# Sample attention of a two-layer decoder step: queries stationary in four column tiles, pages moving, softmax along rows

## The chip, the cores and the metric

The kernel runs as one program on one core of a Trainium2 chip. The metric is device time in microseconds: 3088.49 us is the median of three runs of the kernel before, which lie between 3087.31 and 3088.53. One execution was profiled. Its own time was 3086.54 us, and the span from its first to its last instruction 3084.9 us.

The engines are named as the profile names them: PE is TensorE (PEld its weight loads), DVE VectorE, ACT ScalarE, POOL GpSimd, SP SyncE, which here only issues DMAs. A PE matmul keeps one operand in the array (stationary) and streams the other through it (moving), and writes to PSUM, which has eight banks of 512 f32 columns.

## The reference, cut to what matters

Two layers run over 512 prompt tokens and 8 sample sequences of 4 tokens each. Each layer is a feed-forward half step, a mixer (a recurrent group beside an attention group) and a second feed-forward half step. The change lies in the attention of the sample tokens. For each of them an indexer scores all 2052 keys, the best 256 are chosen, and the softmax runs over those alone:

```python
def select_keys(qi, wi, ki, q_pos, n_sel):
    dots = jnp.einsum('bthd,bsd->bths', qi, ki).astype(F32) * (IDX_DIM ** -0.5)
    score = jnp.einsum('bths,bth->bts', jax.nn.relu(dots), wi.astype(F32) * (IDX_HEADS ** -0.5))
    causal = jnp.arange(ki.shape[1])[None, :] <= q_pos[:, None]
    score = jnp.where(causal[None], score, -jnp.inf)
    _, idx = lax.top_k(score, n_sel)
    ...
def sparse_attend(q, k_sel, v_sel, valid):
    ...
    s = jnp.einsum('btkgd,btskd->btkgs', qg, k_sel).astype(F32) * (HEAD_DIM ** -0.5)
    s = jnp.where(valid[:, :, None, None, :], s, -jnp.inf)
    p = jax.nn.softmax(s, axis=-1).astype(v_sel.dtype)
    o = jnp.einsum('btkgs,btskd->btkgd', p, v_sel)
```

The past keys and values lie in pages of 128 rows, 16 pages for each sequence, found through a page table. There are 8 heads over 2 key heads of width 64, and 4 indexer heads of width 64. The prompt tokens have the same indexer and attention over their own 512 keys, with 128 chosen. All of it is f32.

## The kernel before, in words

The program is written by hand for five engines. Each engine runs its own list in order, and semaphores join them. An outer loop runs over the two layers. In each, the attention stage has this order.

1. **Pages of keys.** A key page and its indexer page are one block of 128 partitions by 192 columns (96 KB): 128 columns of keys (both key heads, 64 rows each) and 64 columns of indexer keys. `kpage[0]` and `kpage[1]` hold 16 pages each. In the kernel before a buffer holds the 16 pages of one sequence, so that a round of both buffers, called `pair`, covers two sequences, and four rounds all eight. Half of the pages are issued by SP and half by POOL. A page costs its queue a read of the page number from memory and one DMA. A buffer is refilled when PE signals `kp_used`.
2. **Page products (`page_products`, L717 to L728).** For every page PE makes two products with the page stationary: the indexer dots (L725, 16 moving columns for each half of the page, 32 in all) and the attention scores (L727, 32 moving columns: 8 heads by 4 tokens). Keys lie along partitions in the result. Round 0 runs ahead of the prompt's indexer, rounds 1 to 3 behind it.
3. **What reads them.** DVE applies relu and the head weights to the dots (`page_index`, L1414) and sums over heads (L1418). ACT copies the scores to `sT` (L1016).
4. **The prompt's indexer.** Twelve products called DOTS (L747) go from PE through an ACT relu (L1026) to a DVE accumulation (L1471, L1476). Then DVE picks the prompt's best 128 keys in 16 rounds of `top_rounds`: three MAX8 (L1491) and three MATCH_REPLACE8 (L1494) in each. In the kernel before, 15 of the 16 rounds stand in the DVE loop over rounds 1 to 3 of the pages, between the two halves of `page_index`.
5. **The prompt loop.** 32 unrolled steps (L1553 on DVE, the loop behind `scores(0)` on PE), one for each block of 128 tokens and head, make the prompt's attention. Beside it DVE and PE find the sample's 256th largest score by bits (L1522, L792), and PE multiplies the chunks of the `ada` weights of this layer's rest (L617). POOL loads the value pages meanwhile, 128 for the layer.
6. **The tail.** DVE makes the sample's mask `scS` (L1593, signal `topk_done`). PE transposes it (L846), DVE adds it to `sT` (L1604), takes the maximum over keys on its own partition (L1609, 7.43 us), POOL the maximum over partitions (L1121). DVE subtracts (L1613), ACT takes the exponential (L1070), PE multiplies with the value pages (L858, probabilities stationary in four column tiles of 32), DVE sums for the denominator (L1617), PE spreads that sum (L864) and transposes the outputs (L867), DVE divides (L1631, L1636). Then ACT and DVE split `y` into a high and a low part (L1078, L1623), and PE starts the output product (L606).

The signals between these steps carry the order. `q_ready` lets the DOTS start, `scT_pe` lets DVE take the sample's scores over, `scS_ready` starts the prompt loop, `topk_done` the tail, `y_parts` the output product.

## Time and profile before

| what | value |
|---|---|
| median of three runs | 3088.49 us |
| profiled execution, its own time | 3086.54 us |
| its span | 3084.9 us |
| PE busy | 2733.8 us, 89% |
| DVE busy | 1231.9 us, 40% |
| ACT busy | 772.9 us, 25% |
| POOL busy | 210.7 us, 7% |
| mean granted PE clock | 0.832 of full speed |

The chain that ended last (the profile follows it back from the last instruction, at each step to what released it) lies on PE for 84% of the span, on DVE for 6%, and "issue" is 4% (waits for nothing that the profile shows). Most of that is the large products of L606. The page loop has 4.3% (L727) and 2.7% (L725) of it, the tail's pieces under 1% each. A busy share says how long an engine was occupied, not that it set the pace: in the stage of the change that has to be read from who waits for whom. The granted clock in a row is a share of full speed: 1.00 is 2.4 GHz, 0.50 is 1.2 GHz, and a value between them is a stretch with some of each.

### The profile page before, as it was taken

To read this page: it belongs to the slowest core of one execution; us is meant where nothing else is said; L and a number is where in the kernel's file an instruction comes from. 1 tells how busy PE (TensorE), PEld (TensorE's weight loads), DVE (VectorE), ACT (ScalarE), POOL (GpSimd) and SP (SyncE) were. 2 spreads that over 40 slices of the span, in tenths; PEclk is the share of its full clock that TensorE was granted. 3 is DMA by queue.
4 is the path that set the end of the run, shared out by engine and by line. 5 is a ranking of instruction groups with operands and counts; after the bars stand their busy time and mean duration, and the time that the engine had idled before them with its cause. 6 is when DMAs were issued, how large, how long until landed. Compare 5 with 4: busy or idle time off the path is not lost.

```text
span 3084.9 us, 57841 instructions
## 1 busy us (share of the span) xinstructions
PE 2733.8 (89%) x21296; PEld 2532.1 (82%) x21296; DVE 1231.9 (40%) x2098; ACT 772.9 (25%) x1076; POOL 210.7 (7%) x395
## 2 busy tenths in 40 slices
PE   5999897987799579999979998979887987799997
PEld 4999796975677569999969997969766767699997
DVE  3333124364643553332243331243656444533312
ACT  2333023231022233332223330232200212333221
POOL 0000001001333000000000000010013320000000
PEclk9999798985555789999969997989755558899998
DMA  6223633212364112222242326233124531133232
GB/s 205 85 86 88 189 87 96 74 37 59 105 176 131 35 55 84 87 87 75 86 144 88 88 85 191 82 89 83 43 58 128 159 105 55 49 88 88 71 90 66
DMA packets 513919, 291.40 MB, mean 94 GB/s; under 512 B 20545, under 2 KB 506594, under 8 KB 513410
## 3 DMA queue, kind: packets, MB, share of 16 engines
q1 hardware_dynamic: 499330, 260.28, 28.9%
q0 software_dynamic: 14464, 29.53, 3.4%
q8 instruction: 69, 1.13, 0.1%
q14 instruction: 56, 0.46, 0.0%
HBM read 285.98 MB, written 3.77 MB: 94 GB/s over the span
## 4 chain that ended last, share of the span: by engine, by line
PE 84%; DVE 6%; issue 4%; DMA 2%; ACT 2%; SPq 0%; DVEq 0%; POOLq 0%; POOL 0%; ACTq 0%
PE ps L606 62%; PE ps L727 4%; PE ps L617 3%; PE ps L774 3%; PE ps L725 3%; PE ps L801 2%; PE ps L626 2%; DMA sb_wslot<-w_ada 2%; PE ps L784 2%; PE ps L589 1%; DVE sb_x L1201 1%; ACT sb_h L903 1%; PE ps L747 1%; DVE sb_h L1195 1%; DVE sb_proj L1609 0%
## 5 line engine op out<-in xcount | busy, mean ns | idle before, releaser
L606 PE MATMUL ps<-sb_h_lo,sb_w_hi 128*128 128x272 f32 x3360 | 696.8, 289 | 0.0
L913 ACT ACTIVATE sb_w_hi<-sb_wslot 128x1024 fp32r<-128x1024 f32 (+2 forms) x322 | 332.9, 1036 | 1442.1 <-PE ps L606 1311.2
L1152 DVE TENSOR_TENSOR sb_w_lo_ffn<-sb_wslot,sb_w_hi 128x1024 fp32r<-128x1024 f32 (+1 forms) x272 | 324.2, 1194 | 777.1 <-ACT sb_w_hi L913 776.6
L606 PE MATMUL ps<-sb_h_hi,sb_w_hi 128*128 128x272 f32 x2816 | 585.9, 289 | 31.2 <-DVE sb_h_lo L1179 31.2
L606 PE MATMUL ps<-sb_h_hi,sb_w_lo_ffn 128*128 128x272 f32 x2816 | 585.3, 289 | 0.0
L606 PEld LDWEIGHTS ps<-sb_h_lo,sb_w_hi 128*128 128x128 f32 x3360 | 531.8, 190 | 0.0
L606 PEld LDWEIGHTS ps<-sb_h_hi,sb_w_hi 128*128 128x128 f32 x2816 | 445.9, 189 | 32.3 <-issue 32.3
L606 PEld LDWEIGHTS ps<-sb_h_hi,sb_w_lo_ffn 128*128 128x128 f32 x2816 | 442.0, 190 | 0.0
L606 PE MATMUL ps<-sb_act_hi,sb_w_hi 128*128 128x272 f32 x1408 | 294.1, 290 | 11.1 <-DVE sb_w_lo_ffn L1152 11.1
L606 PE MATMUL ps<-sb_act_lo,sb_w_hi 128*128 128x272 f32 x1408 | 293.1, 290 | 0.0
L606 PE MATMUL ps<-sb_act_hi,sb_w_lo_ffn 128*128 128x272 f32 x1408 | 292.9, 289 | 0.0
L606 PEld LDWEIGHTS ps<-sb_act_hi,sb_w_hi 128*128 128x128 f32 x1408 | 222.6, 190 | 11.7 <-DVE sb_w_lo_ffn L1152 11.7
L606 PEld LDWEIGHTS ps<-sb_act_lo,sb_w_hi 128*128 128x128 f32 x1408 | 222.6, 190 | 0.0
L606 PEld LDWEIGHTS ps<-sb_act_hi,sb_w_lo_ffn 128*128 128x128 f32 x1408 | 222.2, 190 | 0.0
L617 PE MATMUL ps<-sb_wslot,sb_cT 128*32 128x128 f32 x2304 | 143.6, 407 | 64.7 <-DMA sb_wslot<-w_ada 59.6
L458 POOL DMA_DIRECT2D sb_down<-key_pages x128 | 69.0, 539 | 1921.9 <-issue 1921.9
L1219 DVE SCALAR_TENSOR_TENSOR sb_tsil<-sb_tsil,ps 128x544 f32<-128x544 f32 x88 | 63.5, 721 | 275.5 <-PE ps L606 275.5
L617 PEld LDWEIGHTS ps<-sb_wslot,sb_cT 128*32 128x32 f32 x2304 | 87.2, 157 | 96.3 <-DMA sb_wslot<-w_ada 77.7
L727 PE MATMUL ps<-sb_arena,sb_down 128*128 (+1 forms) x512 | 160.8, 407 | 0.0
L727 PEld LDWEIGHTS ps<-sb_arena,sb_down 128*128 128x128 f32 x512 | 126.5, 308 | 16.1
L1152 DVE TENSOR_TENSOR sb_w_lo_mid<-sb_wslot,sb_w_hi 128x1024 fp32r<-128x1024 f32 (+1 forms) x50 | 59.9, 1205 | 178.6 <-ACT sb_w_hi L913 178.6
L606 PE MATMUL ps<-sb_h_hi_mid,sb_w_hi 128*128 128x272 f32 x544 | 116.6, 296 | 15.6 <-DVE sb_h_lo L1179 15.6
(246 smaller groups left out, 3101.1 us busy)
## 6 DMA issues: line engine op xcount, KB each, us to landing
sb_wslot<-ffn_w_gu SPq DMA_DIRECT2D x176, 512.0 KB, 3.7
sb_wslot<-w_ada SPq DMA_DIRECT2D x144, 512.0 KB, 4.4
sb_wslot<-ffn_w_down SPq DMA_DIRECT2D x64, 512.0 KB, 3.9
sb_wslot<-w_in SPq DMA_DIRECT2D x32, 512.0 KB, 3.8
sb_wslot<-ffn_w_down SPq DMA_DIRECT2D x32, 384.0 KB, 3.3
sb_down<-key_pages POOLq DMA_DIRECT2D x128, 96.0 KB, 2.2
sb_down<-key_pages SPq DMA_DIRECT2D x128, 96.0 KB, 2.0
sb_wslot<-w_out SPq DMA_DIRECT2D x16, 512.0 KB, 4.1
```

What stands on the lines that cost most here:

```text
L458: eng.dma_start(dst.rearrange("p a n -> p (a n)"), src).then_inc(full.sem, 16)
L606: last = mm(ps[:, 2 * pair + b, 0:TH], weights, moving[:, kc, b * TH:(b + 1) * TH], start=first, stop=final)
L617: last = mm(ps[g * CW:(g + 1) * CW, bank, i * P:(i + 1) * P], cT[:, kc, :], wslot[i][:, kc, :], start=(kc < P // CW), stop=(kc >= DC - P / ...
L626: last = mm(ps[:, bank, m * NC_:(m + 1) * NC_], modT[:, m, :], parts_sum, start=True, stop=True)
L725: mm(ps[0:HD, 4 + i, j * 32:(j + 1) * 32], kpage[i][:, j, P:KREC], qiS[:, bass.ds(pair * 2 + i, 1), :, :].rearrange("p a e c -> p (a e c)" ...
L727: last = mm(ps[:, 6 + i, j * 32:(j + 1) * 32], kpage[i][:, j, 0:P], qS[:, bass.ds(pair * 2 + i, 1), :].rearrange("p a c -> p (a c)"), star ...
L774: mm(ps[:, 4 + n % 2, 0:(i + 1) * P], proj[half * HD:(half + 1) * HD, QQ + hd // 2, i * P:(i + 1) * P], head_keys(half, hd // (HEADS // NK ...
L784: last = nc.tensor.transpose(ps[:, 6 + n % 2, j * P:(j + 1) * P], prob[n % 2][:, j * P:(j + 1) * P], ident)
L801: last = mm(ps[:, 2 + i % 2, hd * HD:(hd + 1) * HD], probT[n % 2][:, j * P:(j + 1) * P], vtok[:, j, kv * HD:(kv + 1) * HD], start=(j == 0) ...
L913: act_fn(w_hi[s][:, 0:rows, 0:cols], wslot[i][:, 0:rows, 0:cols], ACT.Copy).then_inc(w_hi_done.sem, 1)
L1152: v.tensor_tensor(w_lo[s][:, 0:rows, 0:cols], wslot[i][:, 0:rows, 0:cols], w_hi[s][:, 0:rows, 0:cols].bitcast(F32), ALU.subtract).then_inc ...
L1219: v.scalar_tensor_tensor(tok2(tsil[:, i, :]), tok2(tsil[:, i, :]), 0.5, halves(2 * i + 1), ALU.mult, ALU.mult).then_inc(act_raw.sem, 1)
```

## The change

The page products are turned round. A buffer now holds four pages of each of four sequences (`kpage[i][:, q, k]`: sequence `4*i+q`, page `4*c+k` of chunk `c`). The queries are stationary, 32 columns for each sequence, and the four sequences take the four column tiles of 32. The pages move: 256 columns for the indexer, 512 for the scores. A row of the result is then a query, and keys lie along the row. ACT reads both results, with relu for the indexer (`chunk_read`). PE makes the sum over heads itself, with stationary weights `head_sum` that DVE forms once (`chunk_sums`). The tail works along rows: PE spreads the mask over the heads (`spread_mask`), DVE adds it and takes the row maximum in one instruction (`masked_chunk`), ACT takes the exponential with the row sum beside it, PE transposes the probabilities back (L904), DVE and ACT copy them out, and the products with the values are as before. The POOL reduction and the DVE passes over 4352 columns go. SP takes 10 of 16 pages of a buffer and POOL 6, and both issue all four rounds ahead of their other DMAs of that place.

```diff
-        KEYS_SP = 8
+        KEYS_SP = 10
...
                 key_loads(sp, True, l, 0)
+                with sp.Fori(1, CHUNKS) as pair:
+                    key_loads(sp, True, l, pair)
 
                 sp.wait_ge(rope_done.sem, rope_done.at(l, 8))
...
+                def page_products(c, i):
+                    pe.wait_ge(kp_full[i].sem, kp_full[i].at(l, c * KEYS_SP + KEYS_SP))
+                    pe.wait_ge(kp_full_pool[i].sem, kp_full_pool[i].at(l, (c + 1) * (PAGES - KEYS_SP)))
+                    pe.wait_ge(id_read.sem, id_read.at(l, c * 2 + (i + 1 - 2)))
+                    hold(pe, passed[1], ks_read.sem, ks_read.at(l, c * 2 + (i + 1 - 2)))
+                    for q in range(Q4):
+                        mm(ps[q * CW:(q + 1) * CW, 4 + i, 0:2 * P].rearrange("p (k n) -> p k n", k=4),
+                           qiS[:, i * Q4 + q, :, :].rearrange("p e c -> p (e c)"), kpage[i][:, q, :, P:KREC],
+                           start=True, stop=True)
+                    for q in range(Q4):
+                        last = mm(ps[q * CW:(q + 1) * CW, 6 + i, :].rearrange("p (k n) -> p k n", k=4),
+                                  qS[:, i * Q4 + q, :], kpage[i][:, q, :, 0:P], start=True, stop=True)
+                    last.then_inc(kp_used[i].sem, 1)
+                def chunk_sums(c):
+                    pe.wait_ge(id_read.sem, id_read.at(l, 2 * c + 2))
+                    out = ps[c * CW:(c + 1) * CW, 2, :].rearrange("p (k e n) -> p e k n", k=4, e=2)
+                    for e in range(2):
+                        for i in range(2):
+                            last = mm(out[:, e], head_sum[:, i, e, :], relu[:, i, :].rearrange("p (k n) -> p k n", k=4),
+                                      start=(i == 0), stop=(i == 1))
...
+                pe.wait_ge(wh_ready.sem, wh_ready.at(l, 1))
+                chunk_sums(0)
+                for i in range(2):
+                    page_products(1, i)
+                chunk_sums(1)
+                page_products(2, 0)
 
                 pe.wait_ge(q_ready.sem, q_ready.at(l, 1))
...
+                page_products(2, 1)
+                chunk_sums(2)
+                for i in range(2):
+                    page_products(3, i)
+                chunk_sums(3)
...
-                with st.loop(NSEQ // 2 - 1, 6 * in_loop, start=1) as pair:
-                    for i in range(2):
-                        n = in_loop * (i + 1) // 2 - in_loop * i // 2
-                        page_index(pair, i, between=lambda: top_rounds(n))
-                top_rounds(ROUNDS - in_loop * (NSEQ // 2 - 1))
+                top_rounds(SEL_P // 8)
...
+                def spread_mask(i, c, bank):
+                    g = slice(c * CW, (c + 1) * CW)
+                    mm(ps[:, bank, :], row_heads[g, i, :], scS[g, 0:SPAN - NS], start=True, stop=True)\
+                        .then_inc(mask_pe.sem, 1)
...
+                for n in range(2 * CHUNKS):
+                    i, c = divmod(n, CHUNKS)
+                    if c == 0:
+                        hold(pe, passed[1], exp_s.sem, exp_s.at(l, i + 1))
+                    if n == 3:
+                        pe.wait_ge(mask_read.sem, mask_read.at(l, 2 * CHUNKS + 2))
...
+                        last = nc.tensor.transpose(ps[:, bank, k * P:(k + 1) * P],
+                                                   sS[:, i, c * 4 * P + k * P:c * 4 * P + (k + 1) * P], ident)
...
+                def chunk_read(c, i):
+                    sc.wait_ge(kp_used[i].sem, kp_used[i].at(l, c + 1))
+                    if c:
+                        sc.wait_ge(chunk_sum.sem, chunk_sum.at(l, c))
+                    act_fn(relu[:, i, :], ps[:, 4 + i, 0:2 * P], ACT.Relu).then_inc(id_read.sem, 1)
+                    act_fn(sS[:, i, c * 4 * P:(c + 1) * 4 * P], ps[:, 6 + i, :], ACT.Copy).then_inc(ks_read.sem, 1)
...
+                for i in range(2):
+                    sc.wait_ge(max_done.sem, max_done.at(l, i + 1))
+                    act_fn(sS[:, i, 0:SK], sS[:, i, 0:SK], ACT.Exp, bias=least[:, i:i + 1], scale=HD ** -0.5,
+                           accum_out=den_s[:, i:i + 1]).then_inc(exp_s.sem, 1)
...
-                hold(pool, passed[2], max_in.sem, max_in.at(l, 1))
-                nc.gpsimd.partition_all_reduce(mxa, mx, P, RMAX).then_inc(pool_max.sem, 1)
...
-                mx3, mxa3 = (m.rearrange("p (s c) -> p s c", s=NSEQ) for m in (mx, mxa))
-                v.tensor_reduce(mx3, sT3.rearrange("p s j c -> p s c j"), AX.X, ALU.max).then_inc(max_in.sem, 1)
...
+                def masked_chunk(n, i, c, bank, cols):
+                    hold(dve, passed[3], mask_pe.sem, mask_pe.at(l, CHUNKS + 2 if c == CHUNKS else n + 1))
+                    part = sS[:, i, c * 4 * P:min((c + 1) * 4 * P, SK)]
+                    v.tensor_tensor_reduce(part, ps[:, bank, cols], part, 1.0, TAKEN, ALU.add, ALU.max,
+                                           most[:, i, c:c + 1]).then_inc(mask_read.sem, 1)
```

Where the change moves instructions, the lists read as follows (line numbers of the changed kernel are some 7 to 70 higher than those of the same code before).

PE of the kernel before, from the last of the DOTS (L747) into the loop over rounds 1 to 3 of the pages:

```order
L747 MATMUL ps<-sb_arena,sb_proj 128x384
L745 REGISTER_ALU
L747 MATMUL ps<-sb_arena,sb_proj 128x512
L152 REGISTER_ALU
L750 UNCONDITIONAL_BRANCH
L750 ISA
L722 ISA
L725 ISA
L725 MATMUL ps<-sb_arena,sb_down 64x32
L727 ISA
L727 MATMUL ps<-sb_arena,sb_down 128x32
```

PE of the changed kernel, from the sums of chunk 0 (L746) through chunk 1 and the first half of chunk 2 (L731 indexer, L735 scores) to the first of the DOTS (L775):

```order
L746 MATMUL ps<-sb_arena 32x4x64 x4
L726 REGISTER_ALU
L727 REGISTER_ALU
L731 MATMUL ps<-sb_down,sb_arena 32x256 x4
L735 MATMUL ps<-sb_down,sb_arena 32x512 x4
L731 MATMUL ps<-sb_down,sb_arena 32x256 x4
L735 MATMUL ps<-sb_down,sb_arena 32x512 x4
L746 MATMUL ps<-sb_arena 32x4x64 x4
L726 REGISTER_ALU
L727 REGISTER_ALU
L731 MATMUL ps<-sb_down,sb_arena 32x256 x4
L735 MATMUL ps<-sb_down,sb_arena 32x512 x4
```

Rounds 1 to 3 stood wholly behind the DOTS. Now chunk 1 and half of chunk 2 stand ahead of them; each pair of rows, x4 and x4, is one half chunk of 16 pages, and the wait for that half's pages stands ahead of it.

DVE of the kernel before, behind the DOTS (L1482 is the last of them):

```order
L1482 TENSOR_TENSOR sb_arena<-sb_arena,sb_cst 128x128 x3
L189 UNCONDITIONAL_BRANCH
L189 ISA
L1412 ISA
L1414 ISA
L1414 SCALAR_TENSOR_TENSOR sb_arena<-ps,sb_arena 64x512
L152 ISA
L1491 MAX sb_arena<-sb_arena 128x8
```

DVE of the changed kernel at the same place (L1536 is L1482 of before, L1545 is L1491):

```order
L1536 TENSOR_TENSOR sb_arena<-sb_arena,sb_cst 128x128 x3
L155 REGISTER_ALU
L1545 MAX sb_arena<-sb_arena 128x8
L155 REGISTER_ALU
L1545 MAX sb_arena<-sb_arena 128x8
```

The instruction that reads a page product out of PSUM (L1414), with its wait for PE, no longer stands between the rounds.

PE of the changed kernel in the tail: the mask spread (L879, L885), the transposes of the probabilities (L904, L910), the products with the values (L921):

```order
L879 MATMUL ps<-sb_y,sb_cst 128x512 x4
L885 MATMUL ps<-sb_y,sb_cst 128x32 x2
L879 MATMUL ps<-sb_y,sb_cst 128x512 x3
L889 ISA
L879 MATMUL ps<-sb_y,sb_cst 128x512
L155 ISA
L904 MATMUL ps<-sb_cst,sb_h 128x128 x12
L898 REGISTER_ALU
L904 MATMUL ps<-sb_cst,sb_h 128x128 x4
L910 MATMUL ps<-sb_cst,sb_h 32x128
L155 ISA
```

In the kernel before, four transposes of the mask (L846) and one small one (L847) stood in the place of all these rows.

## Rows read from the trace of the kernel before

**Rows 1.** Stretches of layers 0 and 1: length, PE, PEld, DVE, ACT, POOL busy, clock, DMA.
```profile
674.50:718.90 44.40, 31.16 (x161) 26.46 (x161) 32.82 (x35) 11.98 (x9) 9.14 (x17) 0.54 0.26 72
737.30:841.50 104.20, 90.27 (x448) 77.47 (x448) 58.17 (x162) 3.58 (x6) 28.59 (x54) 0.50 0.33 94
841.50:1008.00 166.50, 161.11 (x964) 115.94 (x964) 73.67 (x262) 34.62 (x100) 57.23 (x107) 0.50 0.50 144
1008.00:1050.80 42.80, 12.34 (x282) 10.45 (x282) 35.66 (x31) 12.04 (x10) 1.06 (x1) 0.62 0.01 2
2264.10:2369.00 104.90, 90.37 (x448) 77.52 (x448) 58.14 (x160) 3.58 (x6) 28.45 (x53) 0.50 0.33 93
```

**Rows 2.** Waits of DVE from 737 to 841: total us, times, longest us.
```profile
DVE sb_arena L1414 <- PE ps L727: 46.0, 6, 14.6
```

**Rows 3.** Timeline of DVE around the rounds: start us, length us.
```profile
736.65 0.69 DVE L1482 TENSOR_TENSOR sb_arena<-sb_arena,sb_cst 128x128 f32<-128x128 f32 x3
...
752.58 1.46 DVE L1491 MAX8 sb_arena<-sb_arena 128x8 f32<-128x256 f32 x3
...
755.54 1.46 DVE L1491 MAX8 sb_arena<-sb_arena 128x8 f32<-128x256 f32 x3
...
840.62 0.90 DVE L1507 TENSOR_SCALAR sb_arena<-sb_arena 128x256 f32<-128x256 f32 x3
```

**Rows 4.** PE groups by line, 736 to 827: busy us, mean ns, idle before.
```profile
L727 PE MATMUL ps<-sb_arena,sb_down 128*128 x192 | 61.2, 412 | 0.0
L725 PE MATMUL ps<-sb_arena,sb_down 128*64 x192 | 40.6, 305 | 3.0 <-ACT sb_arena L1026 1.6 <-ACT sb_h L1016 0.7 <-issue 0.7
```

**Rows 5.** Timeline of PE in the prompt loop: a chunk of ada products.
```profile
845.34 1.08 PE L617 MATMUL ps<-sb_wslot,sb_cT 128*32 128x128 f32 x16
```

**Rows 6.** Key page DMAs: timeline of SP's queue, then the page's DMA issues.
```profile
616.08 1.70 SPq L458 DMA_DIRECT2D sb_down<-key_pages  x2
688.81 8.91 SPq L458 DMA_DIRECT2D sb_down<-key_pages  x7
688.81 26.09 SPq L458 DMA_DIRECT2D sb_down<-key_pages  x16
sb_down<-key_pages SPq DMA_DIRECT2D x128, 96.0 KB, 2.0
```

**Rows 7.** Timeline of PE: the first page product and the first of the DOTS.
```profile
674.78 0.27 PE L725 MATMUL ps<-sb_arena,sb_down 128*64 128x32 f32 x2 [1.85 <-ACT sb_y L1001]
718.88 3.34 PE L747 MATMUL ps<-sb_proj 64*128 64x256 f32 x5 [12.95 <-DVE sb_arena L1455]
```

**Rows 8.** Timeline of the tail, layer 0, on DVE and PE.
```profile
1007.56 0.44 DVE L1593 TENSOR_SCALAR sb_y<-sb_y 128x544 f32<-128x544 f32 x1
1029.17 0.43 PE L858 MATMUL ps<-sb_proj,sb_h 128*32 128x128 f32 x2 [19.82 <-ACT sb_h L1070]
1038.63 0.42 PE L861 MATMUL ps<-sb_arena,sb_h 32*32 32x128 f32 x8
1041.74 0.50 PE L867 MATMUL ps<-sb_cst,sb_arena 128*128 128x128 f32 x2 [1.92 <-DVE sb_arena L1629]
1050.79 0.82 PE L606 MATMUL ps<-sb_y_hi,sb_w_hi 128*128 128x272 f32 x2 [8.55 <-DVE sb_w_lo_mid L1152]
```

**Rows 9.** Unit prices: timeline rows of PE and DVE, one ACT group by line.
```profile
721.95 0.79 PE L747 MATMUL ps<-sb_arena,sb_proj 64*128 64x256 f32 x1
722.02 1.05 PE L747 MATMUL ps<-sb_proj 64*128 64x512 f32 x1
989.72 1.11 PE L784 MATMUL ps<-sb_cst,sb_arena 128*128 128x128 f32 x4
989.97 0.69 DVE L1560 CUSTOM_DVE_ANT_0 sb_arena<-ps,sb_arena 128x512 f32<-128x512 f32 x1 [3.61 <-issue]
L1070 ACT ACTIVATE sb_h<-sb_h 128x2176 f32<-128x2176 f32 x4 | 8.1, 2017 | 30.8 <-DVE sb_h L1613 30.8
```

**Rows 10.** Timeline of POOL: the last value page of layer 0.
```profile
996.53 0.54 POOL L458 DMA_DIRECT2D sb_down<-v_cache  x1 [0.81 <-issue]
```

More of the change, by code:

```diff
@@ L51 @@
 NEG = -1.0e30
+CW = 32
 TAKEN = -3.0e38
@@ L476, in key_loads @@
                 hold(eng, who, kp_used[i].sem, kp_used[i].at(l, pair))
-                load_pages(eng, a["key_pages"], l, pair * (2 * PAGES) + i * PAGES, first, after, kpage[i], full[i])
+                for n in range(first, after):
+                    q, k = divmod(n, 4)
+                    load_page(eng, a["key_pages"], l, pair * 4 + ((i * Q4 + q) * PAGES + k), kpage[i][:, q, k:k + 1, :],
+                              full[i])
         @block.sync
@@ L1398, in _ @@
                 last.then_inc(tok_read.sem, 1)
+                dve.wait_ge(tok_read.sem, tok_read.at(l, 1))
+                st.link(v.tensor_tensor(own, cbuf.rearrange("p (a q) c -> p a (q c)", a=2),
+                                        own_weight.unsqueeze(1).to_broadcast([P, 2, 2 * CW]), ALU.mult))
+                st.link(v.tensor_reduce(own_sum, own, AX.X, ALU.add))
+                for i in range(2):
+                    last = v.tensor_scalar(head_sum[:, i], head_rows[:, i], own_sum[:, i:i + 1], None, ALU.mult)
+                last.then_inc(wh_ready.sem, 1)
                 decay_rate()
@@ L1430, in _ @@
                 v.tensor_tensor(tc, tc, gl, ALU.mult).then_inc(gelu_in.sem, 1)
-                for i in range(2):
-                    page_index(0, i)
                 dve.wait_ge(root_b.sem, root_b.at(l, 1))
```

284 lines of the change are left out of this document (140 added, 144 removed).

## The prediction

> **What bounds the kernel now.** I read the stretches first, then who waits for whom, then the timeline around each wait. The table of stretches [rows 1] cuts the attention stage of layer 0 into the first pages (674.5 to 718.9), the rounds with the other pages (737.3 to 841.5), the prompt loop and the tail. The reader should see that in the second of these PE is busy for 90.3 of 104.2 us and DVE for 58.2, that PE's clock is 0.50 there (1.2 GHz), and that layer 1 repeats it (104.9). DVE's waits say who sets the pace: 46.0 us in six waits for the page product L727 [rows 2]. A round of DVE takes 2.96 us (752.58 to 755.54, [rows 3]), so the 16 rounds need 47.4, while 103.3 pass between the last of the DOTS (737.3) and the end of the rounds (840.6). PE's pages are the bound here: 192 matmul instructions of 412 ns and 192 of 305 ns fill the time with almost no idle before them [rows 4]. In the prompt loop PE is busy for 161.1 of 166.5 us [rows 1]; the change doesn't touch it. In the tail PE is nearly idle (12.3 of 42.8) and DVE is busy for 35.7: there a chain of single steps sets the time.
>
> The sum is made against the profiled execution, 3086.54 us, which is 1.95 under the median of 3088.49; at the end 1.95 is added.
>
> **The change, part by part. The pages on PE.** The price of four products side by side is in the prompt loop: eight products of 128 columns in column tiles of 32 take 1.08 us at 1.2 GHz [rows 5], two sets of four, so about 0.43 for 128 columns and 0.2 to start. Half a chunk (16 pages) moves 256 and 512 columns: 0.85 + 1.71 = 2.6 us at 1.2 GHz, 1.3 at 2.4. Before, 16 pages cost 16 x 2 x (0.412 + 0.305) less overlap, about 14.7. So PE drops out as the bound, and the question is what comes late next.
>
> **What comes late before the DOTS.** The DOTS now stand behind chunk 1 and half of chunk 2 on PE. Their pages can't be loaded ahead: a buffer is free only when PE has used it. The first half chunk is used at 674.8 + 1.3, and SP goes on 0.7 later, at 676.8 [rows 7]. From there SP issues 30 pages in a row (10 of each 16), and the DOTS need the last. One page costs SP 1.35 (two issues in 1.70, one of them 0.35 long), 1.43 (seven in 8.91) or 1.72 (sixteen in 26.09, a wait for a buffer among them) [rows 6]. I take 1.43, since that row has both queues at work and no wait. The thirtieth is issued at 676.8 + 29 x 1.43 = 718.3, lands 2.0 later, its product takes 2.6: the DOTS begin at 723.1, against 718.88. They lose 4.2 us (1.9 at 1.35; 12.6 at 1.72). POOL has 6 of 16 pages and is through sooner. DVE and ACT, which lose the first `page_index`, are ready well before 718.9 and wait; that gain is not cashed.
>
> **The rounds.** From the start of the DOTS to the end of the rounds 121.7 us passed (718.88 to 840.62). Now DVE has the DOTS, 18.5 to the end of L1482, and 16 rounds in a row, 47.4: together 65.9, so 55.8 less. With the later DOTS the stage gains 51.6 (43.2 to 53.9). What must hide under the rounds, which then end at 789.0: SP's other 30 pages end at 761, land at 763, and the product, ACT's read (about 1) and four sums of 256 columns in one column tile (3.4) end at 771. That leaves 18 us of cover; at 1.72 per page the index ends at 790 and the rounds at 797, still covered. The stores of `kT`, `vT`, `kiT` and the `ada` loads, now behind the pages on SP, start at 762: the first `ada` chunk is wanted behind 789, the stores only in the output product. The small DVE steps for `head_sum` (about 1 us) lie in its wait for the gates. The value pages on POOL end 32.6 us before their products start (996.53, 1029.17, [rows 8, 10]); they start earlier by about as much as their use, so the cover stays.
>
> **The tail.** Counted from `topk_done` (1008.0, end of L1593), the output product began at +42.8 [rows 8]. Now: a mask product moves 512 columns, 1.7 us, the first mask is there at +2.2. The four masks lie in four row strips and four banks. In [rows 9] a product of 256 columns in one row half starts 0.07 before the second instruction of a 512-column product in the other half and ends within it, so row strips run side by side; then DVE is the bound: four pieces at 0.73 (0.69 and its readout, [rows 9]), two small ones and the row maximum, +6.1, and the other half +9.6. ACT's exponential of 2080 columns costs 2.0 by the row of 2176 columns and 0.2 for the sum: +8.4 and, behind the second maximum, +12.0. The transposes cost 1.1 for four, 0.9 one behind the other [rows 9]: those of the first half are done by +12.6 under the second exponential, those of the second by +16.7, DVE and ACT copying out beside them. The products with the values took 9.9 (1029.17 to 1039.05) and take that again: +26.7. From there to the output product 11.7 passed; 2.7 of that was the wait for DVE, which had the denominator's sum, and some 1.0 the division's reciprocal over 256 columns; with a copy in their place I take 8.5: +35.2. The tail gains 7.6. If the masks run one behind the other (1.7 apart), the last is done at +14.7, the second exponential at +18.3, and the gain is 1.5. If PE has reached 2.4 GHz before the values, their 34 sets of four cost 0.21 each, 7.3 instead of 9.9, and the gain is 10.2.
>
> The Trainium skill, in "TensorE: Matmul & The Clock Gate" (Part 3: Packing small matmuls — row/col tiling), gives measured speedups below the number of tiles: 2.38 for three column tiles, 3.07 for four row tiles. An estimate by that page makes half a chunk 10.2 / 3.2 = 3.2 us instead of 2.6, the DOTS 0.6 later and the result 2971.3; four masks would take 2.2, and the tail stays as above. The 1.08 us of [rows 5] against 8 x 0.43 is a ratio of 3.2 as well, but its 0.2 of start is paid once, not for each set, so I keep 2.6.
>
> **Sum.** A layer gains 51.6 + 7.6 = 59.2; two layers 118.4. 3086.5 - 118.4 + 1.95 = 2970. By the bounds a layer gains 44.7 to 64.1, so 2960 to 2999.
>
> **Rivals.** *Masks in turn.* As above, with 6.1 more in each layer: 2982. For it: each mask has its own weight load, and rows show two strips side by side, not four.
>
> *The turned products don't run side by side*, so that the change does not do what it says on PE. Half a chunk costs 10.2; the second half of chunk 1 and the sums push the DOTS to 732.7, 13.8 later, and the stage gains 42.0. The index then ends at 793, under rounds that end at 799. 2 x 49.6 gives 2989. Against it: [rows 5] are the same column tiles, with 128 columns.
>
> *The page queue sets the pace, and the kernel gets slower.* All 60 of SP's pages of chunks 1 to 3 follow from 676.8 without a pause, and nothing else can end the index stage if they are slow. The loop would begin later than before, by more than the tail gives back, when 676.8 + 60 p + 10 passes 841.5 + 7.6, at p = 2.7 us a page. At 3.0 the index ends at 867, a layer loses 26.3 - 7.6 = 18.7, and the time is 3126. For it: SP has more than half the pages, and each costs it a read from memory. Against it: the worst row is 1.72, and DMA is busy 0.26 to 0.33 in these stretches [rows 1].
>
> *The prompt loop runs at 2.4 GHz.* PE is busy nearly all of its 166.5 us at 0.50; at full clock the loop could fall to some 110 (between half of PE's time and now), 55 less in each layer: about 2860. Against it: both layers hold 0.50 through the whole loop, and PE comes to it, as before, out of a wait for DVE.
>
> **How the numbers follow.** Forecast 0.63, masks in turn 0.18, turned products one by one 0.06, pages at 1.7 together with masks in turn (about 2999) 0.06, slow page queue 0.03, warm loop 0.04. The time is the forecast's, 2970. The range 2957 to 2999 holds the first four but for errors in the small terms, and leaves the last two out. About 0.2% (6 us) can be told from no change: faster 0.96, same 0.01, slower 0.03.
>
> **What would show it.** PE idle between the DOTS and the prompt loop; no wait of DVE between rounds; MAX8 of the first round some 18.5 us behind the first of the DOTS, and these at about 723, released by a key page and not by DVE; rounds 2.96 us apart; the prompt loop again 166 us at 0.50; the tail at 35 us, with the DVE mask pieces 0.7 to 0.8 apart (in turn: 1.7). I am wrong if the DOTS begin after 732, if the index ends behind the rounds, or if the loop changes its length.

## The result, and the profile after

The changed kernel takes 2952.76 us (median of 4 runs, 2950.49 to 2960.40) against 3088.51: a ratio of 0.9564 (95% interval 0.9546 to 0.9582). I had said 2970, and 2957 to 2999. The direction and the order of the waits came out as said, but two gains of the sum were put too small, so that the forecast is 17 us too slow and the time lies 4 us outside my range.

The profiled execution took 2960.4. Layer by layer against the trace of before, from the start of the first named product to the start of the next (us):

| stretch | layer 0 before, after | layer 1 before, after | gain | I had said |
|---|---|---|---|---|
| input projection to the prompt loop | 302.56, 247.79 | 302.42, 247.76 | 54.8, 54.7 | 51.6 |
| loop and tail, to the output product | 208.28, 196.97 | 208.24, 195.85 | 11.3, 12.4 | 7.6 |

Together that is 133.1 us. The rest of this one execution lost 7.0, nearly all where `w_ada` is loaded (the first FFN half of layer 1: 312.8 before, 316.3 after); in the profile of a second series the whole rest lost 2.2, so that not every execution pays it in full.

The stretches of the changed kernel, in the columns of [rows 1]: the first pages up to the DOTS, the rounds, the prompt loop, the tail.

```profile
676.00:721.80 45.80, 20.26 (x128) 7.65 (x128) 29.18 (x30) 14.02 (x16) 13.83 (x24) 0.65 0.45 123
739.20:788.50 49.30, 11.99 (x68) 4.29 (x68) 49.23 (x151) 2.62 (x6) 17.10 (x32) 0.64 0.44 130
789.57:955.05 165.48, 161.16 (x964) 115.99 (x964) 72.73 (x257) 34.59 (x100) 55.60 (x104) 0.50 0.50 144
955.05:986.54 31.49, 20.10 (x329) 16.10 (x329) 17.38 (x46) 14.52 (x16) 0.00 (x0) 0.77 0.01 2
```

The second line is where the gain is: 104.2 us with PE busy for 90.3 have become 49.3 with DVE busy for 49.2 and PE for 12.0. The third is the loop of [rows 1] again, 165.5 at 0.50. The fourth shows more of PE in less time, at a higher clock (0.77; before 0.62).

TensorE's timeline ahead of the DOTS and ahead of the prompt loop (start, length, what it is, and in brackets the idle time before it with what ended it):

```profile
719.10 1.08 PE L731 MATMUL ps<-sb_down,sb_arena 128*32 128x256 f32 x8 [8.01 <-DMA sb_down<-key_pages]
719.93 1.97 PE L735 MATMUL ps<-sb_down,sb_arena 128*32 128x512 f32 x8
721.82 3.35 PE L775 MATMUL ps<-sb_proj 64*128 64x256 f32 x5
...
762.68 0.29 PE L785 MATMUL ps<-sb_arena 128*32 128x32 f32 x4
789.57 0.57 PE L801 MATMUL ps<-sb_proj 64*128 64x128 f32 x1 [26.61 <-DVE sb_y L1561]
```

A half chunk takes 2.72 us, from 719.10 to 721.82, and the DOTS stand right behind it; what it waited 8.01 us for is a key page. In [rows 7] the DOTS were released by DVE. The index is ready at 763.0, and then PE waits 26.6 us for DVE, whose rounds follow each other at 2.96 us, as in [rows 3], with nothing between them (timeline of DVE):

```profile
769.81 1.47 DVE L1545 MAX8 sb_arena<-sb_arena 128x8 f32<-128x256 f32 x3
772.77 1.47 DVE L1545 MAX8 sb_arena<-sb_arena 128x8 f32<-128x256 f32 x3
```

The tail of layer 0, lines out of the timelines of PE, DVE and ACT that answer to [rows 8] (the instruction that signals `topk_done`, the first line, ends at 955.05):

```profile
954.61 0.44 DVE L1641 TENSOR_SCALAR sb_y<-sb_y 128x544 f32<-128x544 f32 x1
955.40 2.09 PE L879 MATMUL ps<-sb_y,sb_cst 32*128 32x512 f32 x8 [2.98 <-issue]
958.00 0.69 DVE L1648 CUSTOM_DVE_ANT_0 sb_h<-ps,sb_h 128x512 f32<-128x512 f32 x1 [2.95 <-PE ps L885]
960.98 0.15 DVE L1654 TENSOR_SCALAR sb_arena<-sb_arena 128x1 f32<-128x1 f32 x1
963.10 0.19 ACT L1131 ACTIVATION_READ_ACCUMULATOR sb_h<-sb_h,sb_arena 128x1 f32 x1
963.43 3.65 PE L904 MATMUL ps<-sb_cst,sb_h 128*128 128x128 f32 x16 [3.32 <-ACT sb_h L1131]
963.99 0.15 DVE L1654 TENSOR_SCALAR sb_arena<-sb_arena 128x1 f32<-128x1 f32 x1
966.11 0.19 ACT L1131 ACTIVATION_READ_ACCUMULATOR sb_h<-sb_h,sb_arena 128x1 f32 x1
967.09 3.10 PE L904 MATMUL ps<-sb_cst,sb_h 128*128 128x128 f32 x16
970.23 0.30 PE L921 MATMUL ps<-sb_proj,sb_h 128*32 128x128 f32 x2
977.84 0.42 PE L925 MATMUL ps<-sb_arena,sb_h 32*32 32x128 f32 x8
986.54 0.82 PE L613 MATMUL ps<-sb_y_hi,sb_w_hi 128*128 128x272 f32 x2 [7.34 <-DVE sb_w_lo_mid L1225]
```

Counted from there, the maxima are there at +6.1 and +9.1 (I had said 6.1 and 9.6), the exponentials at +8.2 and +11.3 (8.4 and 12.0), the transposes at +15.2 (16.7); the products with the values take 8.0 us instead of 9.9 and end at +23.2 (26.7); the output product starts at +31.5 (35.2).

### The profile page after: what moved, and what is told of

Read it like the earlier page. It is cut to its first block, busy times and chain, and to the rows that moved or that the text cites. A ratio compares the mean times of both kernels' runs of the same rounds, so it can differ in the third digit from the quotient of the medians.

```text
span 2958.8 us, 55908 instructions
## 1 busy us (share of the span) xinstructions
PE 2569.1 (87%) x20562; PEld 2357.8 (80%) x20562; DVE 1168.7 (39%) x2098; ACT 781.7 (26%) x1106; POOL 192.9 (7%) x361
## 4 chain that ended last, share of the span: by engine, by line
PE 82%; DVE 6%; issue 5%; DMA 3%; SPq 2%; ACT 2%; DVEq 0%; ACTq 0%
PE ps L613 65%; PE ps L624 3%; PE ps L801 3%; PE ps L828 3%; DMA sb_wslot<-w_ada 2%; PE ps L633 2%; PE ps L811 2%; PE ps L596 1%; DVE sb_x L1274 1%; ACT sb_h L964 1%; SPq L461 1%; PE ps L775 1%; DVE sb_h L1268 1%; SPq L463 1%; DVE sb_arena L1548 1%
## 5 line engine op out<-in xcount | busy, mean ns | idle before, releaser
L463 POOL DMA_DIRECT2D sb_down<-key_pages x96 | 53.4, 556 | 1973.1 <-issue 1973.1
L613 PE MATMUL ps<-sb_h_hi_mid,sb_w_lo_mid 128*128 128x272 f32 x544 | 113.9, 291 | 0.0
L613 PEld LDWEIGHTS ps<-sb_h_hi_mid,sb_w_hi 128*128 128x128 f32 x544 | 87.4, 192 | 17.1 <-issue 16.2
```

Of the source, the lines that this page charges most:

```text
L463: eng.dma_start(dst.rearrange("p a n -> p (a n)"), src).then_inc(full.sem, 16)
L613: last = mm(ps[:, 2 * pair + b, 0:TH], weights, moving[:, kc, b * TH:(b + 1) * TH], start=first, stop=final)
```

## Experiments

My theory after the result: (1) the DOTS wait for SP's page queue and nothing else, at a price per page below the 1.43 I took; (2) DVE's rounds alone set the end of the stage; (3) the tail beat the sum because TensorE ran at 2.4 GHz in a part of it. Rivals stand with each run. Lines of a stretch have the columns of [rows 1] throughout.

**The page queue: 8 and 12 of 16 pages on SP.**

```diff
-        KEYS_SP = 10
+        KEYS_SP = 8
```

The second run has 12 in that place.

> SP loads 8 of each 16 key pages instead of 10, POOL 8 instead of 6. Theory A (what sets the start of the DOTS is SP's queue, at 1.34 us a page: (719.1 - 2.0 - 678.2) / 29): the DOTS need 24 of SP's pages instead of 30 and start 6 x 1.34 = 8.0 us earlier in each layer, at about 713.7; POOL with 1.34 us a page is no slower. Time 2953 - 16 = 2937. Rival B (the memory's or the DMA engines' rate sets the price of a page, so that a page moved to POOL makes the others slower): the DOTS stay within 2 us of 721.8 and the time at 2950 to 2953. Rival C (DVE or ACT are what the DOTS wait for next): the DOTS move by less than 4 us though the pages come earlier; DVE's last copy ahead of them ended at 707.1, so A leaves 6 us of room to it.

> The changed kernel with 12 of each 16 key pages on SP's queue instead of 10 (4 on POOL's). Theory A (1.34 us a page on SP sets the start of the DOTS): 6 pages more, 8.0 us later, at about 730, and 2953 + 16 = 2969. Rival B (with fewer pages on POOL each of SP's gets cheaper, since both share the DMA engines): less than 5 us later. By the price of 1.43 that I predicted with, it would be 8.6, which this run can hardly tell from 8.0.

With 12: 2965.87 in one run. The last half chunk ahead of the DOTS starts at 724.42 and the first started at 674.54, so the DOTS begin 52.6 us behind the first half chunk, where the changed kernel has 45.8: 6.8 us later (7.2 in layer 1), nearer to A's 8.0 than to B's "less than 5". SP issues 36 pages in 45.56 us without a pause, 1.29 us a page; in the changed kernel it issues 30 in 38.23, 1.31 a page. (The 1.34 of the two expectations counts a part of the landing as time of the queue: PE starts 2.7 us behind the thirtieth issue, not 2.0.)

With 8: 2936.37, a ratio to before of 0.951 (0.9496 to 0.9525), the number that A gave, but in two parts of which I had only one. POOL's last page is issued at 712.77, later than SP's, and releases PE at 715.13; counted from the first half chunk (677.94) that is 5.9 us earlier, not 8.0. The other part is the clock: in the stretch with the DOTS it was 0.85 instead of 0.50, and from the DOTS to the loop 61.6 us passed instead of 67.8 (61.3 in layer 1). In no other profile on record did the DOTS run above 0.50, not even in that of the pair below, which has the same 8 pages; what raised the clock here stays open, so that a part of this agreement is luck. Some 5 us of these gains went in other stages of that execution.

SP's queue, with 10 pages and then with 12:

```profile
678.49 38.23 SPq L463 DMA_DIRECT2D sb_down<-key_pages  x30
677.04 45.56 SPq L463 DMA_DIRECT2D sb_down<-key_pages  x36
```

PE's timeline with 12 pages:

```profile
724.42 1.08 PE L731 MATMUL ps<-sb_down,sb_arena 128*32 128x256 f32 x8 [10.57 <-DMA sb_down<-key_pages]
```

With 8 pages: the timelines of POOL and PE, then the stretch that holds the DOTS.

```profile
712.77 0.54 POOL L463 DMA_DIRECT2D sb_down<-key_pages  x1 [0.79 <-issue]
715.13 1.08 PE L731 MATMUL ps<-sb_down,sb_arena 128*32 128x256 f32 x8 [5.29 <-DMA sb_down<-key_pages]
```

```profile
717.80:733.00 15.20, 12.80 (x47) 5.39 (x44) 10.07 (x24) 7.31 (x16) 5.92 (x11) 0.85 0.54 148
```

**The DOTS ahead of the pages they don't need.**

```diff
-                chunk_sums(1)
-                page_products(2, 0)
                 pe.wait_ge(q_ready.sem, q_ready.at(l, 1))
...
                 hold(pe, passed[1], relu_ready.sem, relu_ready.at(l, len(DOTS)))
+                chunk_sums(1)
+                page_products(2, 0)
                 page_products(2, 1)
```

(ACT's `chunk_read(2, 0)` moves in the same way.)

> The sums of chunk 1 and the first half of chunk 2 stand behind the DOTS instead of ahead of them, on TensorE and on ScalarE. Theory A (the DOTS wait for nothing but the pages of that half chunk, and DVE's rounds alone set what follows): they start when the second half of chunk 1 is done, 707.9 instead of 721.8, or when DVE's copies are (707.1); the rounds end 13.9 us earlier, the prompt loop begins at 775.7; SP's queue goes on without a pause, the index still ends near 763, 12 us ahead. Time 2953 - 28 = 2925. Rival B (the index has less cover than it seems, since the pages of chunk 3 are then loaded later): the prompt loop is released by the end of the index and not by DVE, and less than 20 us are gained. Rival C (the pages were not what held the DOTS): under 4 us gained.

> Both edits that gained: 8 of 16 pages on SP, and the DOTS ahead of chunk 1's sums and chunk 2. Alone they gained 16.4 and 27.0 us. Theory A (both took away the same wait, and DVE's last copies ahead of the DOTS, which end at 707.1, are the next bound): the DOTS move only from 707.9 to about 707.2, and the time is 2924 to 2926, no sum of the two. Rival B (they add up, as the pages come earlier still): 2953 - 43 = 2910.

The DOTS first: 2925.80, ratio 0.9476 (0.9461 to 0.949), where theory A had 2925; the DOTS begin at 708.50 and the loop at 776.26, still released by DVE. The pair with 8 pages on SP: its profiled execution took 2924.75, as A said; its median is 2919.3 (ratio 0.9444, 0.9424 to 0.9465), of four runs at 2913.6, 2913.8, 2924.8 and 2926.0. The two faster ones have a mean granted clock of 0.864 and the others 0.859 and 0.860, which fits the warm stretches of the loop that are shown below; these two have no profile. The DOTS themselves stand where they stood with the first edit alone (708.62), and what they wait for now is DVE, as the last line shows. So the two edits took the same wait away.

PE's timeline, with the DOTS first and then of the pair:

```profile
708.50 3.35 PE L773 MATMUL ps<-sb_proj 64*128 64x256 f32 x5
776.26 0.57 PE L801 MATMUL ps<-sb_proj 64*128 64x128 f32 x1 [12.02 <-DVE sb_y L1560]
```

```profile
708.62 3.34 PE L773 MATMUL ps<-sb_proj 64*128 64x256 f32 x5 [2.44 <-DVE sb_arena L1517]
```

**Without the rounds.** `top_rounds(SEL_P // 8)` is taken out of DVE's program.

> All 16 rounds of the prompts' choice of keys are left out (47.4 us of DVE in each layer), to lay bare when the index stage ends by itself. Theory A (the index ends 26 us ahead of the rounds, at about 763): the prompt loop begins some 24.5 us earlier than at 789.6, at 765, released by TensorE's index product and DVE's two copies behind it; time about 2953 - 49 = 2904. Rival B (the cover that I predicted, 18 us, is right and the trace's 26.6 us of waiting on TensorE counts something else): 771 to 773, about 2918. Rival C (the pages are slowed by the rounds' end or by nothing else, so the index ends even earlier without them): before 760, under 2895.

2905.96 in one run, and the loop begins at 764.66 instead of 789.57 (PE's timeline):

```profile
764.66 0.37 PE L801 MATMUL ps<-sb_proj 64*128 64x128 f32 x1 [1.11 <-DVE sb_y L1560]
```

A: the index is through 25 us ahead of the rounds, 7 more than I had forecast.

**The tail's clock, by itself.** Into the kernel before, ahead of its products with the values:

```diff
+                pe.wait_ge(max_in.sem, max_in.at(l, 1))
+                for _ in range(26):
+                    nc.tensor.transpose(ps[:, 6, 0:P], ident, ident)
                 hold(pe, passed[1], exp_s.sem, exp_s.at(l, 1))
```

> The kernel before, with one addition: 26 transposes of the identity into an unused bank, on TensorE, between the last maximum of the tail (DVE's L1609 ends at 1022.9) and ACT's first exponential (1028.8), where TensorE was idle for 19.8 us. Theory A (what my tail term missed is TensorE's clock alone: the products with the values ran at a granted clock of 0.80 on the mean, begun at 0.50, behind that idle time, and at 1.00 in the changed kernel, behind the transposes): they shrink from 9.9 to about 7.8 us and the output product behind them starts at a higher clock; a layer gains 2 to 3 us, the time falls by 4 to 6 us to about 3083. Rival B (the products are faster in the changed kernel for their operands: rows of 32 columns that lie side by side instead of a page apart): they stay at 9.9 and the time at 3088.5 or a little above.

The stretch with the products, and PE's timeline from the added transposes on:

```profile
1019.00:1030.10 11.10, 8.46 (x276) 7.38 (x274) 9.02 (x3) 4.73 (x3) 0.00 (x0) 1.00 0.01 3
```

```profile
1014.08 5.34 PE L852 MATMUL ps<-sb_cst 128*128 128x128 f32 x26 [13.69 <-DVE sb_proj L1612]
1020.21 0.30 PE L861 MATMUL ps<-sb_proj,sb_h 128*32 128x128 f32 x2 [0.79 <-ACT sb_h L1073]
...
1027.82 0.42 PE L864 MATMUL ps<-sb_arena,sb_h 32*32 32x128 f32 x8
1030.10 0.70 PE L867 MATMUL ps<-sb_proj,sb_cst 128*128 128x256 f32 x2 [1.86 <-DVE sb_proj L1620]
```

Half of A. The products run at 1.00 and take 8.0 us, as in the changed kernel, with the old operands: B is out. But the time doesn't move (3089.14 against 3090.72, ratio 0.9995, 0.9986 to 1.0004), since behind them stands DVE's sum of the denominators, which ended with the products before and now makes PE wait 1.86 us (last line); the tail takes 42.7 us as ever (42.8 before). In the changed kernel that sum comes with ACT's exponential, ahead of the products, so that nothing of the kind stands behind them; that the clock could pay there only for this is an argument from the two traces, and no run of its own shows it.

In a second run 12 such transposes are added to the changed kernel, in the 3.3 us between the masks and the transposes:

> The changed kernel with 12 transposes of the identity on TensorE between the masks of the tail and the transposes of the probabilities, where it was idle for 3.3 us; nobody reads them. In the changed kernel the 32 transposes of the probabilities still ran at a granted clock of 0.55 on the mean (6.8 us) and only the products with the values behind them at 1.00 (7.8 us). Theory A (the clock rises with the work that TensorE has just done, so it rises earlier here, and the transposes are what the tail waits for): they run at or near 1.00, those of the second half then wait for ACT's exponential (+11.2), the products with the values start 1.5 to 2 us earlier, and so does the output product: 31.5 falls to about 29.8 us. Rival B (transposes don't bring the clock up, or ACT's copies are what they wait for): the tail keeps its 31.5 us, or is later by what the 12 transposes push back (up to 0.5).

PE's timeline there:

```profile
959.76 1.53 PE L893 MATMUL ps<-sb_cst 128*128 128x128 f32 x12 [0.94 <-DVE sb_arena L1651]
962.39 1.94 PE L907 MATMUL ps<-sb_cst,sb_h 128*128 128x128 f32 x16 [1.10 <-ACT sb_h L1134]
965.39 1.94 PE L907 MATMUL ps<-sb_cst,sb_h 128*128 128x128 f32 x16 [0.96 <-ACT sb_h L1134]
```

The first 16 transposes of the probabilities fall from 3.65 to 1.94 us, and the second 16 then wait for ACT, as A said. From the first mask to the output product 29.3 us pass in both layers. But the same stretch takes 29.5 to 31.1 in the twelve tails of six profiles without the edit (31.1 is the one I had started from), so all of A's 1.7 can't be put down to it. The time of the one run is 2952.07, no change that can be told.

**The loop's clock.** The changed kernel once more:

> The changed kernel once more, nothing edited. In its first profiled run the attention stage and the tail gained 66.1 us in layer 0 and 67.1 in layer 1 (133 in all), but the stages with w_ada loads lost some 10 (the first FFN half of layer 1 took 316.3 us against 312.8 before), and that run was 8 to 10 us above the three others. Theory A (the loads had bad luck in that one run): the time is about 2953, the stages with w_ada loads are back near the durations of before in most runs, and the attention stage and the tail keep their 66 to 67 us per layer. Theory B (the change itself slows those loads, by the place of its own loads in memory or in the queue): every profile shows the 316 us, and the time of 2953 comes from an attention stage that is faster still than in the first profile.

Median 2953.0 of 5 runs (2942.31 to 2953.67), ratio 0.9555 (0.9542 to 0.9568). In the profiled one, 2942.31, layer 0 gains 55.2 and 12.8, together 1 to 2 us more than A had; the first FFN half of layer 1 takes 314.4, between A's and B's. (In the other profiles with this change it takes 313.8 to 315.5, and 313.7 in a second profile of the kernel before, with an edit elsewhere; so the 316.3 is the longest on record, and whether the change costs these loads a microsecond stays open.) What I had not looked for is in layer 1: its loop and tail are 10.9 us shorter than in the first profile, for the reason that the stretches of that loop show:

```profile
2249.16:2382.70 133.54, 132.20 (x807) 93.75 (x808) 59.24 (x219) 29.50 (x89) 48.53 (x91) 0.50 0.51 152
2382.70:2400.60 17.90, 16.36 (x158) 12.85 (x156) 10.77 (x33) 5.10 (x11) 6.82 (x13) 0.96 0.67 192
```

The last 18 us ran at nearly full clock. A profile of the run with the DOTS first (2917.4, where its others took 2924.6 to 2929.9) has such a stretch as well; PE's timeline where it begins and where it ends, and the stretch:

```profile
2265.24 1.06 PE L837 MATMUL ps<-sb_cst,sb_arena 128*128 128x128 f32 x4
2266.24 1.07 PE L624 MATMUL ps<-sb_wslot,sb_cT 128*32 128x128 f32 x16
...
2278.04 1.90 PE L633 MATMUL ps<-sb_cst,sb_modT 128*128 128x9 f32 x16
```

```profile
2267.20:2280.40 13.20, 13.20 (x151) 9.84 (x147) 10.56 (x39) 5.48 (x17) 4.50 (x10) 1.00 0.83 242
```

It opens behind four transposes and a chunk of `ada` products and closes with L633's 16 products of 9 columns. A third one is in the kernel before, in the profile of the run with 26 transposes (3078.9, its other runs 3085.9 to 3092.5): layer 0, 889.2 to 902.7, behind the same products and up to the same 16. So it doesn't come from the change. Of the 20 loops on record whose instructions nobody edited, these three have such a stretch, though the same products stand in all of them. Each shortens loop and tail by 10 to 11 us, which is the size of the spread of these runs. So dense products were added, whose results nobody reads:

```diff
                 scores(0)
+                dense(4, 256)
...
                     if hd == 0 and i:
                         pe.wait_ge(yt_read.sem, yt_read.at(l, i - 1))
-                        ada_transposes(l, 5 + i - 1, 1)
+                        dense(4, 256)
+                        mod_sums(5 + i - 1)
...
+                def dense(n, cols):
+                    for _ in range(n):
+                        mm(ps[:, 1, 256:256 + cols], ident, cst[:, 0:cols], start=True, stop=True)
```

`mod_sums` is `ada_transposes` with a `dense(1, 128)` behind each product; the second run leaves these out.

> The changed kernel with products added to the prompt loop that nobody reads: four of 256 columns ahead of it and at the first head of each further tile of tokens, and one of 128 columns behind each of the 16 products of 9 columns (L633). In one profile of the changed kernel the loop of layer 1 ran at a granted clock of 1.00 for some 15 us and was 10.9 us shorter; the stretch began behind four transposes and a chunk of ada products, and it ended with L633. Theory A (L633's narrow products are what takes the clock down in the loop, and dense products bring it up): the loop runs mostly at 1.00 and falls from 165.5 to 100 to 125 us; 2820 to 2870. Rival B (the clock stays at 0.50 whatever stands between the loop's steps): the added products cost 14 x 0.85 + 48 x 0.43 = 33 us in each layer, and the time is about 3018.

> As the run with dense products in the prompt loop, but without the 128-column products between the 16 narrow ones of L633: the four products of 256 columns ahead of the loop and at each further tile stay. Theory A (L633 takes the clock down again right behind the block that brought it up): the loop of layer 0 with its tail stays near that of the changed kernel, 196 us plus up to 14 x 0.85 = 12, and the time at 2953 to 2975. Rival B (the blocks alone bring the clock up and it stays up through L633): loop and tail fall to about 167 us as with both, or a few less, since 48 x 0.22 = 10 us of added products are gone; about 2885 to 2903.

With both: 2903.34 in one run, 50 less than the changed kernel, with work added. Loop and tail fall to 166.8 us, the loop itself to 122; up to the first block behind the start (818.5) it stays at 0.50, then it runs at 0.98, until DVE's last steps leave PE waiting. The two stretches, and the one wait of PE for a DMA behind them:

```profile
788.45:818.50 30.05, 29.87 (x200) 21.39 (x201) 16.68 (x69) 7.17 (x28) 11.70 (x22) 0.50 0.60 173
818.50:900.40 81.90, 81.90 (x814) 61.66 (x813) 47.74 (x176) 28.28 (x72) 29.53 (x56) 0.98 0.67 193
```

```profile
PE ps L935 <- DMA sb_down<-v_cache: 12.4, 1, 12.4
```

That wait is in the tail: POOL's value pages, whose cover I had counted as safe, are late once the loop is 43 us shorter. With 13.7 in layer 1 it accounts for 26 of the 33 us by which 2903 is over A's 2870. Without the dense products between the narrow ones: 2925.3 in one run, between A and B. At the first two tiles the clock rises behind the block and falls again behind L633's products; at the third it stayed up. Both layers show this. The stretches ahead of, with and behind L633 at the first tile, and behind the third:

```profile
819.00:821.00 2.00, 2.00 (x7) 1.64 (x7) 1.75 (x5) 0.43 (x2) 0.59 (x2) 0.50 0.82 248
822.50:824.50 2.00, 2.00 (x21) 1.90 (x20) 0.00 (x0) 0.00 (x0) 0.86 (x2) 0.93 0.12 33
826.00:828.00 2.00, 2.00 (x23) 1.49 (x22) 1.74 (x8) 0.99 (x3) 0.53 (x1) 0.55 0.70 192
910.00:920.00 10.00, 10.00 (x99) 6.83 (x99) 6.33 (x22) 4.22 (x11) 3.49 (x7) 1.00 0.68 198
```

The best version joins the pair, the dense products and, on SP, a value page of the last two sequences behind each `ada` chunk:

```diff
-                pieces(ADA2, ada, first=5 * DC, rounds=RPF)
-                pieces(ADA2, ada, first=5 * DC, start=RPF, rounds=3 * RPF)
+                sp.wait_ge(kp_used[0].sem, kp_used[0].at(l, 4))
+                hold(sp, passed[0], kp_used[1].sem, kp_used[1].at(l, 4))
+                for s, start in ((6, 0), (7, PAGES // RING)):
+                    with sp.Fori(start, start + PAGES // RING) as u:
+                        for n in range(RING):
+                            piece(ADA2, u, n, rows(ada[:, :, bass.ds(u * (RING * P) + (5 * DC + n) * P, P)]))
+                            k = u * RING + (n - start * RING)
+                            load_page(sp, a["v_cache"], l, k + s * PAGES, vpage[s][:, bass.ds(k, 1), :], vp_full[s])
...
-                for s in range(NSEQ):
+                for s in range(NSEQ - 2):
```

> Three edits on the changed kernel: those of the pair (8 of 16 key pages on SP, DOTS ahead of the sums of chunk 1), the dense products of the prompt loop, and, new, the value pages of the last two sequences on SP's queue, one behind each ada chunk, instead of on POOL's. With the dense products alone the loop of layer 0 fell from 165.5 to 122 us, but the tail then waited 12.4 us for value pages, which POOL finished at 939 as before. Theory A (POOL's queue was the next bound, at 1.4 us a page): with 96 pages on POOL it is through 40 us earlier, the tail is back at 31 us, and a layer gains 43 us over the pair: 2922 - 86 = 2836. Rival B (SP's page loads hold up the ada chunks behind them, and the loop waits for those): the loop gains less than 25 us and TensorE waits for DMA in it; above 2872.

> As the run with dense products and split value pages, with 20 more dense products of 256 columns in TensorE's idle time ahead of the prompt loop (13.4 us in the pair). Theory A (dense products bring the clock up, and with the loop right behind them it stays up from the first step, where it stayed at 0.50 for the first 30 us before): the loop loses 10 us more in each layer: about 2816. Rival B (the clock comes down again in the first steps, which are the narrowest): no gain against that run, or a loss of up to 3.6 us a layer where the products outlast the idle time.

The best version takes 2836.41, ratio 0.9181 to the kernel before (0.9148 to 0.9214): A's 2836. Loop and tail take 153.4 us, and PE waits for no DMA in them. With 20 more dense products ahead of the loop: 2839.93 (0.9196, 0.9162 to 0.9229), nothing gained, B. They did bring the clock up, to 0.93, and it was down again in the loop's first steps; the stretches ahead of the loop and at its start:

```profile
758.00:773.70 15.70, 11.44 (x52) 8.66 (x50) 15.58 (x50) 0.18 (x1) 5.35 (x10) 0.93 0.67 195
773.70:780.00 6.30, 6.24 (x27) 4.55 (x31) 1.94 (x11) 1.06 (x4) 2.59 (x5) 0.50 0.17 50
```

## Why the prediction was right or wrong

*PE's pages drop out as the bound: right.* A half chunk takes 2.72 us against 2.6. One by one it would be 10.2 by my estimate from [rows 5], so four column tiles give a factor of about 3.75. The estimate of 3.2 us that I drew from the Trainium skill, "TensorE: Matmul & The Clock Gate" (Part 3: Packing small matmuls — row/col tiling), was too high: the measurement decides.

*The DOTS wait for SP's thirtieth page: right in the mechanism. The first step that failed is the price of a page, "I take 1.43".* SP issues the 30 pages at 1.31 us each. This lies below all three rows of [rows 6], 1.35, 1.43 and 1.72, so the bound at 1.35 was no bound. Those rows come from a loop that loads four pages in a turn, and the 1.43 has one turn of the loop in it. The changed kernel has no such loop (`load_pages` gave way to pages written out one by one, in a part of the edit that the section on the change doesn't show):

```diff
-                load_pages(eng, a["key_pages"], l, pair * (2 * PAGES) + i * PAGES, first, after, kpage[i], full[i])
+                for n in range(first, after):
+                    q, k = divmod(n, 4)
+                    load_page(eng, a["key_pages"], l, pair * 4 + ((i * Q4 + q) * PAGES + k), kpage[i][:, q, k:k + 1, :],
+                              full[i])
```

Two neighbouring pages on SP's timeline, in the kernel before across a turn of the loop (inside a turn it is the 1.70 of [rows 6]), and in the changed kernel:

```profile
692.93 2.10 SPq L458 DMA_DIRECT2D sb_down<-key_pages  x2
682.66 1.63 SPq L463 DMA_DIRECT2D sb_down<-key_pages  x2
```

From issue to issue (the last 0.35 is the second issue itself) that is 1.75 across a turn, 1.35 inside one, and 1.28 in the changed kernel, where the longer steps (up to 1.9) are those at a new buffer or a new chunk. That the loop is the cause is read from these rows and the edit; no run changed it alone. The other terms went the other way by less: SP went on 2.5 us behind the start of the first half chunk and not 2.0, and PE started 2.7 behind the thirtieth issue and not 2.0. (The terms of the working add up to 722.9; its 723.1 holds 0.2 that no row gives.) Counted from the first half chunk, the DOTS come 45.8 us later and not 48.3: 2.5 us in each layer.

*Rounds back to back, covering the index: right.* From the DOTS to the loop 123.6 us became 67.8, 55.9 less against the 55.8 of the sum. The cover was 25 us and not 18, most of it for the same price of a page, over 60 pages.

*The loop unchanged: right in this kernel* (165.5 at 0.50 in layer 0). The rival of a warm loop got a chance of 0.04 for a whole loop; I did not see that part of a loop can be warm in some executions, for some 11 us.

*The tail: the second step that failed, and the larger one, is "The products with the values took 9.9 (1029.17 to 1039.05) and take that again".* The 9.9 were begun at 0.50 behind 19.8 us of idle time, while in the changed kernel masks and transposes stand ahead of them, and they take 8.0, at 1.00 in all twelve tails of the six profiles above. I had that case only as a bound, 7.3 and a gain of 10.2, and gave no reason for the slow one. Of the 3.7 us by which layer 0 beat the sum, the products are 2.0, the transposes (of which the last 16 took 3.10 us here and down to 1.91 in other profiles, against 3.65 for the first) 0.8, the earlier maxima and exponentials 0.7, and the rest 0.2. So the gain is 11.3 and 12.4, past the bound, and up to 13 in the other profiles. The first run on the clock alone shows that the clock and not the operands made the products faster, and that with DVE's sum still behind them the faster products gain nothing.

*Masks in turn: wrong.* Eight instructions, that is four masks of 512 columns, take 2.09 us together, where in turn they would take 6.8; DVE's pieces follow each other at 0.61 us (958.00, 958.62, 959.23, 959.84). *Turned products one by one* and *the page queue sets the pace* are ruled out by 2.72 and 1.31.

*The sum.* 59.2 a layer were 66.1 and 67.1: 3.1 to 3.2 more from the pages and the start of the DOTS (2.5 of it as above, and some 0.6 because the first half chunk itself began earlier), 3.7 to 4.8 more from the tail. Both terms lie past the fast end of their bounds, the stage with 54.8 against 53.9 and the tail with 11.3 and 12.4 against 10.2, so a range that ended at 64.1 a layer could not reach the result.

## What to carry to other kernels

A price that was measured behind idle time holds only behind idle time. When a change puts TensorE work ahead of a stage, price the stage at the clock that this work leaves, and ask which engine stands behind it, since a faster stage in front of a tie gains nothing.

Before a queue's price is taken from rows, look at what the queue executes for each transfer there, and whether the change alters that: here it wrote out a loop, and the price fell below every row. After the change read the new first wait: here it named a page that the waiting work didn't need, and moving two lines was worth 27 us more.

A loop in which TensorE is busy all the time is not thereby a loop at full clock; look at the granted clock before calling it bound by its work.

## What the runs showed of the hardware

- The prompt loop keeps PE busy for 161 of 165.5 us at a granted clock of 0.50. Without any edit to it, 3 of 20 loops have a stretch of 13 to 18 us at 0.96 to 1.00, and after the dense products it runs at 0.98 for 82 us. The rises seen in it follow wide products (a dense block, or four 128-column transposes with an `ada` chunk), but most such products are followed by no rise. The falls stand behind L633's 16 products of 9 columns, in the narrow first steps, or at the loop's end, where PE waits for DVE. What decides whether the clock holds, as at the third tile, is not settled. The Trainium skill, in "TensorE: Matmul & The Clock Gate" (Part 1: The HAM clock gate), says that the throttled clock is the resting state and that activity releases it; busy time as the profile counts it does not tell that activity here.
- 26 transposes of 128 columns brought PE from 0.50 to 1.00 in the old tail, ahead of the products with the values, with nothing else running on it (5.34 us in layer 0, behind 13.69 us of idle time).
- Two queues that share the pages: from issue to issue inside a buffer SP mostly takes 1.26 to 1.28 us a page with the loads written out (1.29 to 1.32 over 24 to 36 pages, with 8, 10 or 12 of 16 pages on it), and POOL 1.33 to 1.34 (712.77 and its neighbours, with 4, 6 or 8). Neither price changed by more than that with what the other queue carried.
